# Prompt attention with key units that end at multiples of 512, taken one by one on TensorE

## What was changed

The boundaries of the units move: a unit now covers the keys of one chunk of 512, and the unit on the diagonal is the narrow one, with 1 to 4 blocks. The units of a tile still run from the latest keys to the earliest. The scan's second buffer `left_odd` goes; the odd tiles of the first eight end in the middle of `left` instead, where VectorE writes a one once for each pair of heads. TensorE, ScalarE and VectorE step by single units instead of pairs: a score, the transposes of five units back, and after every second unit the values of a pair. ScalarE copies turned weights out ahead of the sigmoids of the new unit, where it did so behind those of both. The ring of turned weights grows from 4 to 6 slots. The code speaks of pieces of a unit; with `UB = KB` each unit has exactly one.

```diff
-        KB = 4
+        KB, UB = 4, 4
-        Z, A, LT, LA = 4, 4, 3, 4
+        A, AT, TAKES, LT = 4, 6, 4, 5
-        left_odd = sb("left_odd", [P, 2, 2 * CW_ + 1])
-        aT = sb("aT", [P, A, KB, P])
+        aT = sb("aT", [P, AT, KB, P])
...
-        units = [... for j in range(t // KB + 1) for hh in range(2)]
+        units = [... for j in reversed(range(t // UB + 1)) for hh in range(2)]
-        def keys(t, j):
-            hi = t + 1 - KB * j
-            return max(0, hi - KB), hi
+        def keys(n):
+            t, j = units[n][1:3]
+            return UB * j, min(UB * (j + 1), t + 1)
...
 # TensorE, score
-                for part in (1, 2):
-                    at = lo
-                    while at < hi:
-                        c = at // KB
-                        to = min(hi, (c + 1) * KB)
-                        mm = pe.matmul(out[:, (at - lo) * P:(to - lo) * P], q,
-                                       qk((pr * CHUNKS + c) % CRING, hh)[:, part, (at - c * KB) * P:(to - c * KB) * P],
-                                       start=(part == 1 and at == lo), stop=(part == 2 and j > 0 and to == hi))
-                        at = to
+                for part in (1, 2):
+                    mm = pe.matmul(out[:, at:at + (hi - lo) * P], q,
+                                   qk((pr * CHUNKS + lo // KB) % CRING, hh)[:, part, 0:(hi - lo) * P],
+                                   start=(part == 1), stop=(part == 2 and not on_mask))
...
 # TensorE, order
-            for m in range(N // 2 + LA):
-                for hh in range(2):
-                    if m < N // 2:
-                        score(2 * m + hh)
-                for hh in range(2):
-                    if LT <= m < N // 2 + LT:
-                        turn(2 * (m - LT) + hh)
-                if m >= LA:
-                    times_v(m - LA)
+            for n in range(N + LT + 3):
+                if n < N:
+                    score(n, 0)
+                if 0 <= n - LT < N:
+                    turn(pieces_of[n - LT][0])
...
+                if n % 2 and 0 <= n - LT - 2 < N:
+                    times_v((n - LT - 2) // 2)
...
 # ScalarE, order
-            for m in range(N // 2 + LT):
-                for hh in range(2):
-                    if m < N // 2:
-                        weights(2 * m + hh)
-                for hh in range(2):
-                    if m >= LT and not by_dve(2 * (m - LT) + hh):
-                        turned(2 * (m - LT) + hh)
+            for n in range(N + LT):
+                old = [p for p in pieces_of[n - LT] if not by_dve(p)] if n >= LT else []
+                for p in old[:1]:
+                    turned(p)
+                if n < N:
+                    weights(n)
...
 # VectorE, order
-            for m in range(N // 2 + LA + 1):
-                for hh in range(2):
-                    if LT <= m < N // 2 + LT and by_dve(2 * (m - LT) + hh):
-                        turned(2 * (m - LT) + hh)
-                for hh in range(2):
-                    if m < N // 2:
-                        scan(2 * m + hh)
+            for n in range(N + LT + 4):
+                for p in pieces_of[n - LT] if LT <= n < N + LT else []:
+                    if by_dve(p):
+                        turned(p)
+                if n < N:
+                    scan(n)
...
+                if n < N and n == first_of[units[n][0], 0] + 1:
+                    set_odd_end(units[n][0])
```

More of the change, by code:

```diff
@@ L866, in stage_b @@
         sb, ps, sem = st.sb, st.ps, st.sem
-        KB = 4
-        CW_ = KB * P
+        KB, UB = 4, 4
+        CW_, UW = KB * P, UB * P
         PAIRS, CHUNKS, CRING = H0 // 2, NT // KB, 6
-        Z, A, LT, LA = 4, 4, 3, 4
+        A, AT, TAKES, LT = 4, 6, 4, 5
         ident, ident_b, mask, bias, one, warm = early.ident, early.ident_b, early.mask, early.bias, early.one, early.warm
@@ L878, in stage_b @@
         left = sb("left", [P, 2, NT * P + 1])
-        left_odd = sb("left_odd", [P, 2, 2 * CW_ + 1])
-        aT = sb("aT", [P, A, KB, P])
+        aT = sb("aT", [P, AT, KB, P])
         skip(early.V + KB * W0 * 4)
-        take = sb("take", [P, A, CW_])
+        take = [sb(f"take{i}", [P, UW]) for i in range(TAKES)]
         a = sb("a", [P, A, CW_])
@@ L885, in stage_b @@
         o_sb = sb("o_sb", [P, 2, CW_])
-        p_z = [ps(f"z{i}") for i in range(Z)]
+        p_z = [ps(f"z{i}") for i in range(4)]
         p_a = [ps(f"a{i}") for i in range(2)]
         p_o = [ps(f"o{i}") for i in range(2)]
-        s_set, s_cast = sem("set"), early.s_cast
+        s_set, s_cast, s_one = sem("set"), early.s_cast, sem("odd_end_set")
         st.sems += early.sems
@@ L896, in stage_b @@
         block = st.block()
-        END = NT * P
+        END, ODD_END = NT * P, 2 * KB * P
         def qk(slot, hh):
@@ L904, in v_of @@
             return early.v[:, t, :] if t < KB else v_rest[:, t - KB, :]
-        units = [(pr, t, j, hh) for pr in range(PAIRS) for t in range(NT) for j in range(t // KB + 1) for hh in range(2)]
+        units = [(pr, t, j, hh) for pr in range(PAIRS) for t in range(NT) for j in reversed(range(t // UB + 1)) for hh in range(2)]
         N = len(units)
@@ L910, in stage_b @@
             first_of.setdefault((pr, t), n)
-        def keys(t, j):
-            hi = t + 1 - KB * j
-            return max(0, hi - KB), hi
[L916 to L921, removed]
-            pr, t, j, hh = units[n]
[L923 to L927, removed]
@@ L929, in by_dve, with diagonal, end_of @@
-        def by_dve(n):
+        def keys(n):
+            t, j = units[n][1:3]
+            return UB * j, min(UB * (j + 1), t + 1)
+        def diagonal(n):
+            return units[n][2] == units[n][1] // UB
+        pieces, pieces_of = [], []
+        for n in range(N):
+            lo, hi = keys(n)
+            parts = [(n, at, min(at + KB, hi)) for at in range(lo, hi, KB)][::-1]
+            pieces_of.append(range(len(pieces), len(pieces) + len(parts)))
+            pieces += parts
+        def end_of(t):
+            return ODD_END if t < 2 * KB and t % 2 else END
@@ new lines, in left_at, with at_of, scans_to, last_reader @@
+        def left_at(n, k):
+            t = units[n][1]
+            return end_of(t) - (t + 1 - k) * P
+        def at_of(n):
+            return n % 4, 0
+        scored_after = [[n - 4 if n >= 4 else None] for n in range(N)]
+        def scans_to(p):
+            return p + 1
+        def last_reader(n, lo, hi):
+            pr, t, j, hh = units[n]
+            a0, a1 = left_at(n, lo), left_at(n, hi)
+            found = None
+            for p in range(pieces_of[n][0]):
+                m, klo, khi = pieces[p]
+                if units[m][3] == hh and left_at(m, klo) + 1 < a1 and a0 <= left_at(m, khi):
+                    found = p
+            return found
@@ L930, in by_dve, with end_readers, turned_out @@
+        def end_readers(pr):
+            return max((p + 1 for p, (m, klo, khi) in enumerate(pieces) if units[m][0] == pr - 1
+                        and left_at(m, klo) < ODD_END <= left_at(m, khi)), default=0)
+        def by_dve(p):
+            n = pieces[p][0]
             return n % 2 == 0 and n // 2 % 3 < 2
-        def turned_out(eng, n):
-            done = sum(by_dve(i) for i in range(n + 1))
-            if by_dve(n):
+        def turned_out(eng, p):
+            done = sum(by_dve(i) for i in range(p + 1))
+            if by_dve(p):
@@ L935, in turned_out, with aT_free @@
                 eng.wait_ge(s_aT[1], done)
             else:
-                eng.wait_ge(s_aT[0], n + 1 - done)
+                eng.wait_ge(s_aT[0], p + 1 - done)
+        def aT_free(eng, p):
+            if p >= AT:
+                eng.wait_ge(s_av, pieces[p - AT][0] // 2 + 1)
         def load_qk(eng, pr, c, hh):
@@ L990, in _, with score @@
             pe.wait_ge(s_cast, 3)
-            def score(n):
+            def score(n, i):
                 pr, t, j, hh = units[n]
-                if j == 0 and hh == 0 and t % KB == 0:
+                p = pieces_of[n][i]
+                _, lo, hi = pieces[p]
+                if i == 0 and hh == 0 and t % KB == 0 and diagonal(n):
                     g = pr * CHUNKS + t // KB
                     pe.wait_ge(s_qk[g % CRING], 96 * (g // CRING + 1))
[L997 to L1000, removed]
+                if scored_after[n][i] is not None:
+                    pe.wait_ge(s_scan, scans_to(scored_after[n][i]))
+                z, at = at_of(n)
+                at += (lo - keys(n)[0]) * P
+                out = p_z[z]
@@ L1001, in score @@
                 q = qk((pr * CHUNKS + t // KB) % CRING, hh)[:, 0, t % KB * P:(t % KB + 1) * P]
+                on_mask = diagonal(n) and i == 0
                 for part in (1, 2):
-                    at = lo
-                    while at < hi:
-                        c = at // KB
-                        to = min(hi, (c + 1) * KB)
-                        mm = pe.matmul(out[:, (at - lo) * P:(to - lo) * P], q,
```

(152 more changed lines are left out.)

## The program it belongs to

```python
def stick_breaking_block(q, k, v, bias, q_pos, k_pos):
    z = jnp.einsum('bqhd,bkhd->bhqk', q.astype(f32), k.astype(f32)) / math.sqrt(SB_HEAD_DIM)
    z = z + bias.astype(f32)[None, :, None, None]
    mask = k_pos[None, :] < q_pos[:, None]
    log_keep = jnp.where(mask, jax.nn.log_sigmoid(-z), 0.0)
    suffix = lax.cumsum(log_keep, axis=3, reverse=True) - log_keep
    a = jnp.where(mask, jnp.exp(jax.nn.log_sigmoid(z) + suffix), 0.0)
    return jnp.einsum('bhqk,bkhd->bqhd', a, v.astype(f32))
```

## Baseline

| | |
|---|---|
| median of 3 runs | 3044.09 us (3037.6 to 3044.7) |
| profiled execution, its own time | 3042.75 us |
| its span in the trace | 3041.1 us |
| PE busy, share of the span | 2888.2 us, 95% |
| DVE / ACT / POOL busy | 1568.4 / 1200.0 / 772.8 us |
| mean granted TensorE clock | 0.98 |
| transposes (L1022) | x1088, first start 638.2 us, last 1089.9 us |
| scan (L1103) | 128x512 x272, mean 1110 ns |
| sigmoids (L1066, L1068) | x320 each, 208.1 and 200.4 us |

### One profiled run, no edit

How to read it: one execution, slowest core, us unless ns; L and a number is a source line. 1 busy time by engine, 2 the same in 40 slices (tenths; PEclk the granted TensorE clock), 3 DMA queues, 4 the chain that set the end, 5 groups by cost and what they waited for, 6 DMA issues and landing times. The chain is left out here.

```text
span 3041.1 us, 56357 instructions
## 1 busy us (share of the span) xinstructions
PE 2888.2 (95%) x21173; PEld 2489.2 (82%) x21173; DVE 1568.4 (52%) x2410; ACT 1200.0 (39%) x2965; POOL 772.8 (25%) x1153
## 2 busy tenths in 40 slices
PE   8999999999999988999899999999996999987999
PEld 6787899988888877755699999998985888876866
DVE  5562134158888964321355555552116777765252
ACT  6421111169999953332321121121225666653000
POOL 2330000046666632122000000000005666641020
PEclk9999999999999999999999999999997999998999
DMA  4443111361440247789721222222234656545243
GB/s 145 130 142 118 45 36 49 99 173 67 104 102 5 67 154 246 247 301 335 228 65 63 63 81 67 63 77 74 71 96 111 149 151 186 140 109 163 87 123 116
DMA packets 402537, 368.80 MB, mean 121 GB/s; under 512 B 83060, under 2 KB 326721, under 8 KB 397141
## 3 DMA queue, kind: packets, MB, share of 16 engines
q1 hardware_dynamic: 387737, 331.67, 37.0%
q0 software_dynamic: 10240, 33.56, 3.3%
q10 hardware_dynamic: 4320, 0.37, 0.1%
HBM read 250.86 MB, written 114.84 MB: 120 GB/s over the span
## 5 line engine op out<-in xcount | busy, mean ns | idle before, releaser
L1993 PE MATMUL D_ps_y<-D_x_hi,D_w_hi 128*128 128x416 f32 x1280 | 454.3, 355 | 5.6 <-PEq L130 3.5
L1995 PE MATMUL D_ps_y<-D_x_hi,D_w_lo 128*128 128x416 f32 x1280 | 452.2, 353 | 0.0
L1994 PE MATMUL D_ps_y<-D_x_lo,D_w_hi 128*128 128x416 f32 x1280 | 448.6, 350 | 0.0
L1103 DVE TENSOR_TENSOR_SCAN B_left<-B_ps_z,B_left,B_one 128x512 f32<-128x512 f32 (+3 forms) x272 | 289.8, 1110 | 81.6 <-ACT B_ps_z L1068 79.2
L1153 POOL TENSOR_TENSOR B_a<-B_take,B_left 128x512 f32<-128x512 f32 (+3 forms) x272 | 255.8, 958 | 125.3 <-PE B_ps_a L1022 82.9
L1993 PEld LDWEIGHTS D_ps_y<-D_x_hi,D_w_hi 128*128 128x128 f32 x1280 | 241.6, 189 | 7.9 <-issue 3.8
L1995 PEld LDWEIGHTS D_ps_y<-D_x_hi,D_w_lo 128*128 128x128 f32 x1280 | 241.2, 188 | 3.4
L1994 PEld LDWEIGHTS D_ps_y<-D_x_lo,D_w_hi 128*128 128x128 f32 x1280 | 241.0, 188 | 2.8
L1066 ACT ACTIVATE B_take<-B_ps_z,B_bias 128x512 f32<-128x512 f32 (+3 forms) x320 | 208.1, 651 | 27.0 <-PE B_ps_z L1012 19.1
L1068 ACT ACTIVATE B_ps_z<-B_ps_z,B_bias 128x512 f32<-128x512 f32 (+3 forms) x320 | 200.4, 626 | 0.0
L2197 DVE SCALAR_TENSOR_TENSOR D_out<-D_ext,D_tap,D_out 128x2048 f32<-128x2048 f32 x72 | 169.3, 2352 | 2.5
(11 more groups left out here) (487 smaller groups left out, 6722.1 us busy)
## 6 DMA issues: line engine op xcount, KB each, us to landing
scratch_strips<-D_out SPq DMA_DIRECT2D x32, 1040.0 KB, 4.8
scratch_turned<-A_turned SPq DMA_DIRECT2D x64, 256.0 KB, 3.0
D_w_raw<-in_w_in_odd SPq DMA_DIRECT2D x32, 512.0 KB, 6.0
B_qk<-scratch_turned SPq DMA_DIRECT2D x23, 384.0 KB, 9.9
scratch_mixT<-A_gate SPq DMA_DIRECT2D x8, 1040.0 KB, 3.9
D_x_lo<-scratch_xT SPq DMA_DIRECT2D x5, 1664.0 KB, 11.2
A_x<-in_x_prompt SPq DMA_DIRECT2D x16, 512.0 KB, 4.1
C_pg_held<-in_cache_k SPq DMA_DIRECT2D x32, 256.0 KB, 3.6
```

The source lines that it names most:

```text
L1103: dve.tensor_tensor_scan(buf[:, hh, at:at + w][:, ::-1], p_z[n % Z][:, 0:w][:, ::-1], one[:, 0:1].to_broadcast([P, w]), buf[:, hh, at + w: ...
L1993: pe.matmul(dst, w_hi[:, slot, k, :], x_hi[n][:, k, :], start=(k == 0), stop=False)
L1994: pe.matmul(dst, w_hi[:, slot, k, :], x_lo[n][:, k, :], start=False, stop=False)
L1995: mm = pe.matmul(dst, w_lo[slot][:, k, :], x_hi[n][:, k, :], start=False, stop=(k == KC - 1))
```

## Expected

The prediction took TensorE to bound the prompt attention: 8 to 9 us saved on score matmuls, against about 5 us for finer interleaving, net about 4 us less. It forecast 3040 us, range 3024 to 3056.

## On the chip

Run time went up by 1.3%.

The changed kernel takes 3082.53 us (median of 4 runs, 3081.53 to 3083.81) beside 3043.58 us of the kernel before: 1.0127 times as long, 95% interval 1.0115 to 1.014, some 39 us slower. All of it lies in the prompt attention. From its first score to the start of its last value product the stage took 460.0 us before (631.80 to 1091.8) and takes 499.4 us now (633.06 to 1132.5).

What follows compares the result with a forecast made beforehand.

Steps and rivals of the forecast that it cites:

- what bounds the stage: Prompt attention: TensorE bounds it, about 99 us busy in 100; the stage lasts about 455 us, nothing outside is touched.
- the term for the new order: TensorE, prompt attention: two more changes of operand kind for each of 160 pairs, 0.03 us a pair, about 5 us lost.
- the gain of the boundaries: TensorE's score matmuls: 928 become 640 as splits at multiples of 512 keys go, 8 to 9 us saved.
- its way to the slower side: TensorE: each extra operand change exposes a 0.1 us weight load, 16 us in all, 3052 us; slower by over 0.3%: 0.27.
- ScalarE in one clause: ScalarE, 94% busy, turns weights out before taking new scores and can hold back part of the gain; no size given.
- a step is a step: Engine waits in the stage: smaller steps and the deeper ring may shorten them, but TensorE idles only about 1 us in 100.

## Afterwards

### Why the prediction was wrong

The prediction was 3040 us, a gain of about 4 us; the kernel took 3082.5 us. Its reading of what bounds the stage before the change was right, and one term of its sum was right. The step that failed is the term for the new order: 5 us, for weight loads exposed on TensorE. What the runs show in its place is about 50 us, nearly all of them waits of TensorE for other engines.

**The main cause** is the place of the copy-out of turned weights in the new order. In single steps TensorE takes the values of a pair right behind the transposes of the unit that follows it, so the copies of that pair must be out within one or two steps of about 1.5 us. (Where nothing waits, the transposes of a pair's second unit and the values of the pair start 1.43 us apart.) To meet this the change puts the copy ahead of the two sigmoids in ScalarE's program, and there ScalarE stands still until TensorE has done the transposes of the same step: 57.3 us between 645 and 1080 us, where the view of waits lists nothing for its copies before the change. Late sigmoids make late scans on VectorE, VectorE's copies stand behind the scans, and TensorE waits for those copies. With the values taken one pair later and the sigmoids put first again, still in single steps, the kernel took 3040.9 us; with only the values later, copies ahead, 3077.0 us. These two differ in ScalarE's order alone, and that is 36 us. With only the sigmoids put first it took 3127.3 us, since TensorE then waited 71.9 us in the same stretch for the copies ahead of the values. So either is enough for a loss, the short distance from transposes to values or the order of ScalarE that was chosen to live with it, and only the mending of both takes it away.

**Right: what bounds the stage.** Before the change TensorE did, at 99 us busy in 100, and nothing outside the stage moved: the stage grew by 39.4 us (460.0 to 499.4) and the span by 38.6. After it TensorE is busy 91 to 92 in 100, and the waits between the engines set the pace.

**Right: the gain of the boundaries.** The score matmuls that no longer split at multiples of 512 keys were put at 8 to 9 us. With the new boundaries and the deeper ring, but all engines in pairs as before, the kernel took 3032.3 us beside 3042.8, a gain of 10 us (4 to 15 by the interval). What the ring alone gives was not measured.

**Wrong: the price of the alternation.** The alternation is the finer order of scores, transposes and values. The prediction sought its price on TensorE, as weight loads exposed by a change of operands: 5 us, which it said no row fixed, or 16 us in its way to the slower side. (That sum counts one change for each of 160 pairs, where the prediction itself names two; its 0.1 us each would give 32 us.) On TensorE it costs next to nothing: 3.03 us for a full pair in single steps against 3.01 us in pairs, and 160 x 0.02 is 3 us, an estimate from one pair of each. The price was paid in waits between engines. Of the about 50 us from 3032.3 to 3082.5, TensorE's waits for copies and for GpSimd make 41 (over the whole stage 43.9 us, against 2.9 with all engines in pairs), and two dips of its clock about 3.4. No term of the sum held them.

**Wrong: ScalarE in one clause.** That ScalarE at 94% busy "can hold back part of what is left" was the right place, and was given no number. The number could be had: by the distance of starts, a full pair is 2.92 us of ScalarE (four sigmoids at 0.57, 4/3 copies at 0.48) beside 3.01 us of TensorE. With 3% to spare ScalarE cannot make up for stops, and here it was made to wait for the engine that waits for it: the change set an instruction whose input comes late in the step ahead of two whose input comes early. In one place of the trace ScalarE stood 0.87 us in front of a copy, and the sigmoids behind it started 1.13 us after TensorE had gone on from their scores. The Trainium skill, PSUM — Partial Sum Buffer, section "Engine vs sequencer instructions", states that the queues of ScalarE, VectorE and GpSimd are strict FIFO; the trace agrees for ScalarE in that place, where no sigmoid passed the copy in those 0.87 us.

**Wrong: a step is a step.** The prediction let the smaller steps only help: they "may shorten waits", and TensorE's 1 us of idle in 100 left little to shorten. That took the 1 us for a property of the work. It was a property of the distances: in pairs, each copy had a whole pair, about 3 us, between the transposes that made it and the values that read it. With that distance given back and the sigmoids first again, TensorE's waits for other engines in single steps were 8.5 us between 645 and 1080 us, where the change has 38.2.

Left open: whether the 9 us between the mended single steps (ratio 0.9993, 0.998 to 1.0006) and the pairs (0.9969, 0.9951 to 0.9987) are real, as the intervals overlap; and whether another order on VectorE alone would have taken the loss away. With only the values later, TensorE's matmuls waited 31.4 us for VectorE's copies and not at all for ScalarE's, so there the loss comes by way of VectorE; that wait fell to 4.5 us when ScalarE's order alone was changed besides. VectorE's order was not changed alone.

### What to carry to other kernels

When a software pipeline is cut into finer steps, count for each producer and consumer how many steps, and how many us, lie between them, on every engine of the loop: a distance of "one pair" that turns into "one unit" is half the time. Where two engines of a loop are both near full, as here, keep work queued in front of each: put first in a step what is ready first, and give a late result more distance rather than a place at the head of the queue. Undoing one edit can make things worse where two edits lean on each other, as it did here (3127.3 us), so try them crossed.

### What the runs showed of the hardware

Switching TensorE between scores, transposes and values more often was nearly free. Four transposes take 0.35 us from start to start between two score units and 0.52 ahead of the values, where they take 0.48 in a run of eight; a score unit takes 0.57 or 0.56 beside 0.52 in a run of two, and the sums for a full pair agree within 0.02 us (3.03 and 3.01).

A wait that was removed at one place of a closed loop came back at another, with the time nearly the same (9.4 us ahead of the values gone, 9.0 us more ahead of the transposes; 3082.5 and 3077.0 us).

In the changed kernel two stops of TensorE of 1.77 us were each followed by a granted clock of 0.50 for some 3.4 us, so that each cost about 1.7 us beyond its own length, an estimate.
